# A two-layer mixer and expert kernel: three edits to the order in which rows and weights are loaded and split

## The edit

Three edits. (1) The transfers of `xr` and `yt` at a layer's end are issued by SyncE in place of GpSimd, with the same waits. (2) The first three weight halves are split between the norm tiles in place of after them: the high part of half i after norm tile i, the low part of half t-1 after row tile t-1. In the first projection job the context segment waits for two row tiles, and the latent segment for all six. (3) In layer 2, SyncE issues expert 0's down weights ahead of expert 1's gate and up weights; from the third of them on they wait for the stores of the normed rows and for the router's transposes, whose buffers they overwrite.

```diff
 (SyncE, expert loads of a layer)
                         if late:
                             sp.wait_ge(*W("pair_used", down_pair(e - 1, d) + 1))
+                        elif d == 2:
+                            for i in range(2):
+                                sp.wait_ge(*W(f"xn_out{i}", 16 * len(main) // 2))
+                            sp.wait_ge(*W("u2T_done", len(main)))
                         sp.dma_start(wraw[:, GU + 2 * d:GU + 2 * d + n, 0:D], src[:, 2 * d:2 * d + n, :]).then_inc(
...
                 if L:
                     raw_gate_up(0, False)
+                    raw_down(0, False)
                     raw_gate_up(1, True)
-                    raw_down(0, False)
                     with sp.Fori(2, NE) as e:
                         raw_gate_up(e, True)
                         raw_down(e - 1, True)
                     raw_down(NE - 1, True)
-                    continue
...
+                    sp.wait_ge(*W("pair_used", PAIRS * NE))
+                else:
...
+                    sp.wait_ge(*W("unit_used", UNITS * NE))
+                sp.dma_start(into(xr, 0), part(x1_d, 0)).then_inc(S("xr_in0"), 16)
+                sp.wait_ge(*W("scattered", 32 + 16 * NE))
+                for p in range(len(pairs(main))):
+                    sp.dma_start(into(yt, p), part(y_d, p)).then_inc(S(f"yt_in{p}"), 16)
+                for p in range(1, len(pairs(main))):
+                    sp.dma_start(into(xr, p), part(x1_d, p)).then_inc(S(f"xr_in{p}"), 16)

 (TensorE, first projection job)
                         if i == 0 and kind == "g":
                             pe.wait_ge(*W("act_job", jobs.index(("norm", NT - 1)) + 1))
-                            pe.wait_ge(*W("ul_made", NT))
+                            pe.wait_ge(*W("ul_made", NCT))
                         w_hi, w_lo = split(needed(halves, kind, i))
                         for s in (0, 1) if kind == "xbc" else segs(main):
+                            if i == 0 and kind == "g" and s == 1:
+                                pe.wait_ge(*W("ul_made", NT))

 (ScalarE, norm jobs)
                         if i:
                             rows_high(i - 1)
+                        if i < LEAD:
+                            weights_high(i)
                         if i == NT - 1:
                             rows_high(i)
-                            weights_high(LEAD - 1)

 (VectorE, norm jobs)
                     if t:
                         rows_low(t - 1)
+                    if 1 <= t <= LEAD:
+                        weights_low(t - 1)
                 rows_low(NT - 1)
-                for h in range(LEAD + 2):
+                for h in range(LEAD, LEAD + 2):
                     weights_low(h)

 (GpSimd, end of a layer)
-                pool.dma_start(into(xr, 0), part(x1_d, 0)).then_inc(S("xr_in0"), 16)
-                pool.wait_ge(*W("scattered", 32 + 16 * NE))
-                for p in range(len(pairs(main))):
-                    pool.dma_start(into(yt, p), part(y_d, p)).then_inc(S(f"yt_in{p}"), 16)
-                for p in range(1, len(pairs(main))):
-                    pool.dma_start(into(xr, p), part(x1_d, p)).then_inc(S(f"xr_in{p}"), 16)
```

More of the change, by code:

```diff
@@ L669, in _ @@
                     raw_down(NE - 1, True)
-                    continue
[L671 to L676, removed]
+                    sp.wait_ge(*W("pair_used", PAIRS * NE))
+                else:
+                    load_gate_up(0)
+                    with sp.Fori(1, NE) as e:
+                        load_gate_up(e)
+                        load_down(e - 1)
+                    load_down(NE - 1)
                     sp.wait_ge(*W("h_rows", 3 * NE))
                     load_params(sp, L + 1)
+                    sp.wait_ge(*W("unit_used", UNITS * NE))
+                part = lambda d, p: d[pairs(main)[p][0] * P:(pairs(main)[p][0] + 2) * P, :].rearrange("(t p) n -> p t n", p=P)
+                into = lambda b, p: b[:, pairs(main)[p][0]:pairs(main)[p][0] + 2, :]
+                sp.dma_start(into(xr, 0), part(x1_d, 0)).then_inc(S("xr_in0"), 16)
[4 more added lines that the diff above has]
+                    sp.dma_start(into(xr, p), part(x1_d, p)).then_inc(S(f"xr_in{p}"), 16)
         @block.tensor
@@ L2293, in _ @@
                     pool.dma_start(gpb2[:, st, :], gp_d[L, 1, st, :].partition_broadcast(P)).then_inc(S("gpb_in"), 16)
-                part = lambda d, p: d[pairs(main)[p][0] * P:(pairs(main)[p][0] + 2) * P, :].rearrange("(t p) n -> p t n", p=P)
-                into = lambda b, p: b[:, pairs(main)[p][0]:pairs(main)[p][0] + 2, :]
-                pool.dma_start(into(xr, 0), part(x1_d, 0)).then_inc(S("xr_in0"), 16)
-                pool.wait_ge(*W("scattered", 32 + 16 * NE))
-                for p in range(len(pairs(main))):
-                    pool.dma_start(into(yt, p), part(y_d, p)).then_inc(S(f"yt_in{p}"), 16)
-                for p in range(1, len(pairs(main))):
-                    pool.dma_start(into(xr, p), part(x1_d, p)).then_inc(S(f"xr_in{p}"), 16)
                 for n in range(len(main)):
```

## The computation

```python
for i in range(DEPTH):                       # DEPTH = 2
    u_lat = rms_norm(x, mix_pre_g[i]) * (1.0 + sc1) + sh1
    u_ctx = rms_norm(ctx, mix_pre_g[i]) * (1.0 + csc1) + csh1
    m_lat, m_ctx = token_mixer(u_lat, u_ctx, w_in[i], ..., not last)
    x = x + g1 * rms_norm(m_lat, mix_post_g[i])
    u = rms_norm(x, moe_pre_g[i]) * (1.0 + sc2) + sh2
    x = x + g2 * rms_norm(expert_choice_ffn(u, router_w[i], exp_w_gate[i], exp_w_up[i], exp_w_down[i]), moe_post_g[i])
    ...                                      # the same for ctx, in the first layer only

def expert_choice_ffn(u, router_w, w_gate, w_up, w_down):    # 16 experts, width 1408
    affinity = softmax(u @ router_w)
    gate, idx = top_k(swapaxes(affinity, 1, 2), cap)
    sel = u[idx]
    hdn = silu(sel @ w_gate) * (sel @ w_up)                  # per expert
    out = (hdn @ w_down) * gate
    y = zeros.at[idx].add(out)                               # scattered back to the rows
```

## Where the time went without the edit

| what | value |
|---|---|
| time, median of 3 runs | 3146.18 us (3145.55 to 3148.52) |
| profiled execution, its own time | 3146.51 us |
| its span in the trace | 3144.8 us |
| TensorE busy | 2638.5 us (84%) |
| VectorE busy | 2051.1 us (65%) |
| ScalarE busy | 1364.1 us (43%) |
| GpSimd busy | 462.4 us (15%) |
| GB/s in the six slices of 78.6 us from 2437 to 2909 us | 398, 404, 402, 401, 402, 404 |
| GB/s over the whole span | 244 |
| issue to landing, SyncE, `whalf` from `w_in`, 512 KB, median | 4.0 us |
| issue to landing, SyncE, `wslot` from `w_out`, 1024 KB, median of the 9 from 2270 to 2470 us | 5.1 us |

### One profiled run, no edit

The page is one execution under the profiler, slowest core; times in us unless marked ns, Lnnn a source line. Parts: engine busy times, 40 slices in busy tenths (PEclk is TensorE's granted clock), DMA queues, the critical chain, the costliest instruction groups (busy, mean ns, idle before and its releaser), DMA issues.

```text
span 3144.8 us, 36788 instructions
## 1 busy us (share of the span) xinstructions
PE 2638.5 (84%) x13179; PEld 1798.9 (57%) x13179; DVE 2051.1 (65%) x2372; ACT 1364.1 (43%) x2090; POOL 462.4 (15%) x478
## 2 busy tenths in 40 slices
PE   4999997897858999999996779888894978888773
PEld 3778785666746777777774668765572322222221
DVE  2999997876457998999995799997753211111112
ACT  5221434435647787787884522426352211121111
POOL 0220005530024010000001110025300000000001
PEclk8999999998969999999998899989996999999997
DMA  7764210025567999999997323110347999999996
GB/s 259 240 223 169 66 41 27 14 94 201 192 249 280 384 376 380 377 381 381 376 375 247 102 74 90 47 41 14 122 173 309 398 404 402 401 402 404 403 405 236
DMA packets 257917, 766.99 MB, mean 244 GB/s; under 512 B 19118, under 2 KB 107246, under 8 KB 257806
## 3 DMA queue, kind: packets, MB, share of 16 engines
q1 hardware_dynamic: 232231, 691.61, 58.1%
q0 software_dynamic: 18880, 68.30, 7.0%
q10 hardware_dynamic: 6695, 5.60, 0.5%
HBM read 727.66 MB, written 37.78 MB: 243 GB/s over the span
## 4 chain that ended last, share of the span: by engine, by line
PE 49%; DVE 23%; DMA 11%; SPq 8%; ACT 4%; issue 2%; POOL 0%; DVEq 0%; ACTq 0%; POOLq 0%
PE PS L993 24%; DVE cacc L1720 10%; SPq L659 7%; PE PS L952 6%; PE PS L755 6%; DMA wraw<-in_exp_w_gate 5%; DMA wraw<-in_exp_w_down 4%; PE PS L1040 3%; DVE acc L1672 2%; PE PS L775 2%; PE PS L684 2%; DVE wlow L1688 2%; PE PS L936 1%; SPq L650 1%; PE PS L830 1%
## 5 line engine op out<-in xcount | busy, mean ns | idle before, releaser
L1942 DVE TENSOR_TENSOR wlo<-wr,whi 128x1408 fp32r<-128x1408 f32 (+1 forms) x427 | 593.7, 1456 | 52.6 <-ACT whi L1455 52.6
L1455 ACT CAST whi<-wr 128x1408 fp32r<-128x1408 f32 (+1 forms) x432 | 508.1, 1242 | 43.1 <-PE PS L993 37.7
L1720 DVE SCALAR_TENSOR_TENSOR cacc<-vT,par,cacc 128x783 f32<-128x783 f32 (+1 forms) x464 | 429.2, 925 | 14.2
L1040 PE MATMUL PS<-wraw,selF 128*64 128x512 f32 (+1 forms) x1536 | 346.9, 596 | 94.5 <-DMA wraw<-in_exp_w_up 60.3
L755 PE MATMUL PS<-uhi,whigh 128*128 128x512 f32 (+1 forms) x896 | 319.8, 357 | 42.2 <-DVE wlow L1688 42.1
L755 PE MATMUL PS<-uhi,wlow 128*128 128x512 f32 (+1 forms) x896 | 314.4, 351 | 0.0
L755 PE MATMUL PS<-ulo,whigh 128*128 128x512 f32 (+1 forms) x896 | 314.3, 351 | 0.0
L1040 PEld LDWEIGHTS PS<-wraw,selF 128*64 128x64 f32 x1536 | 108.6, 143 | 324.1 <-issue 197.1
L2016 DVE TENSOR_TENSOR gB<-PS,gB 64x1408 f32<-64x1408 f32 x16 | 25.9, 1616 | 367.8 <-ACT gB L1526 367.8
L2260 POOL TENSOR_TENSOR eps<-masks 128x1 f32<-128x1 f32 x64 | 41.1, 642 | 1359.6 <-DVE idg L1936 979.2
L755 PEld LDWEIGHTS PS<-uhi,whigh 128*128 128x128 f32 x896 | 173.9, 194 | 81.0 <-issue 37.4
(11 more groups left out here) (297 smaller groups left out, 4652.1 us busy)
## 6 DMA issues: line engine op xcount, KB each, us to landing
wr<-in_exp_w_gate SPq DMA_DIRECT2D x128, 704.0 KB, 7.3
wr<-in_exp_w_up SPq DMA_DIRECT2D x128, 704.0 KB, 7.5
wr<-in_exp_w_down SPq DMA_DIRECT2D x176, 512.0 KB, 5.5
wraw<-in_exp_w_gate SPq DMA_DIRECT2D x64, 1408.0 KB, 24.2
wraw<-in_exp_w_up SPq DMA_DIRECT2D x64, 1408.0 KB, 24.5
wraw<-in_exp_w_down SPq DMA_DIRECT2D x80, 1024.0 KB, 21.0
aslot<-in_ada_w SPq DMA_DIRECT2D x44, 1024.0 KB, 8.2
whalf<-in_w_in SPq DMA_DIRECT2D x80, 512.0 KB, 4.0
```

The source lines that it names most:

```text
L1040: m = pe.matmul(dst(kk, b, w), x_[kk], wraw[:, slot + kk, f:f + w], start=first, stop=last[kk])
L1455: act.copy(whi[:, slot, 0:width], wr[:, slot, 0:width]).then_inc(S("hi_made"), 1)
L1720: chain(STT(a, vT[:, j, v0 + k + 1:v0 + k + 1 + vw], tap(k + 1), a, ALU.mult, ALU.add))
L1942: TT(wlo[:, slot, 0:width], wr[:, slot, 0:width], whi[:, slot, 0:width].bitcast(F32), ALU.subtract).then_inc(S("lo_made"), 1)
```

## Timing with the edit

The edit saved 0.55% of the run time.

| kernel | median | runs |
|---|---|---|
| before | 3146.99 us | 3145.55 to 3148.52, 5 runs |
| changed | 3130.59 us | 3126.33 to 3131.90, 5 runs |

The ratio is 0.9945 with a 95% interval of 0.9932 to 0.9959: 16.4 us by the medians, and 12.9 to 21.4 us by the interval. The profiled execution of the changed kernel is its fastest, 3126.33 us with a span of 3124.6 us, so the two traces lie 20.2 us apart, 3.8 us more than the medians.

What follows compares the result with a forecast made beforehand. The prediction took layer 2's expert loop to be bound by its weight transfers, at 398 to 404 GB/s. Its terms, -9 - 8.5 - 1 + 3 = -15.5 us, gave 3130.7 us, 3122 to 3139 eight times in ten.

Steps and rivals of the forecast that it cites:

- the early loads: Expert 0's down weights moved ahead of layer 2's expert loop: 14.3 us of transfers, less 5 us given back, net -9.
- the split in layer 1: In layer 1 the context segment of the projection may start earlier, put at -1 us.
- the end of layer 1: First yt transfer at layer 1's end, 8.93 us and on the path, was to become 3.5 us shorter.
- the largest term: Ahead of layer 2's expert loop, 5.77 MB fetched in idle transfer time shorten it one for one, 14.3 us at 404 GB/s.
- What the early loads give back: Ahead of layer 2's expert loop, sharing engines with y_d's clearing and the first gather, plus a short gap, costs 5 us.
- the first term that missed: The 5 us expected to be lost to shared engines ahead of layer 2's expert loop and a short gap.
- The short gap in the loop: In layer 2's expert loop, expert 2's weights wait for the shifted releases; counted within the 5 us not won.
- The layer ends: First yt transfers at both layers' ends, 8.93 and 10.59 us, shorten by 3.5 and 5 us; net -8.5.
- the second term that missed: The 3.5 us to come off the first yt transfer at the end of layer 1.
- the end of layer 2: First yt transfer at layer 2's end, 10.59 us and on the path, was to become 5 us shorter.
- The split: Splitting first weight halves between norm tiles: projection start -1 us in layer 1, +3 us in layer 2.

## Review

### Why the prediction came out where it did

The forecast was 3130.7 us, with a saving of 15.5; the measured medians are 3130.59 and 16.4. Its agreement to 0.1 us is luck. The forecast started from 3146.18 us, the median before of the first three runs, where five runs gave 3146.99, and the terms missed in opposite directions: read by stages, the early loads were worth 10.9 us in place of 9 and the split in layer 1 2.0 in place of 1, and the end of layer 1 only 2.2 us in place of 3.5. The mechanism that carries the largest term, the bytes moved ahead of the loop, was right.

**The main cause: 5.77 MB of weights moved into idle transfer time ahead of a loop that is bound by transfers.** The prediction said that bytes fetched before layer 2's expert loop shorten it one for one, 14.3 us at 404 GB/s. Shown: without early loads the loop took 695.0, 697.3 and 694.6 us in three kernels, mean 695.6; with all of them early 680.7, 683.1, 681.0 and 681.0 us in four, mean 681.4. That is 14.2 us. In the two windows of 10 us just ahead of the loop the transfers moved 170 and 26 GB/s before, and 417 and 185 in the changed kernel. With 2.10 of the 5.77 MB early it took 691.0 us. The saving follows the bytes. The loop is bound by transfers in both kernels: over it they were busy all the time and moved 394 GB/s, the last two columns of these windows.

```profile
core 0: us, PE busy (x) PEld busy (x) DVE busy (x) ACT busy (x) POOL busy (x), PEclk, DMA share, GB/s
2410.00:3104.00 694.00, 561.35 (x2536) 190.18 (x2535) 121.84 (x186) 127.28 (x157) 40.99 (x59) 0.96 1.00 394
```

```profile
2409.00:3089.80 680.80, 553.48 (x2536) 189.21 (x2536) 121.90 (x186) 127.81 (x158) 41.48 (x61) 0.97 1.00 394
```

The first is of the kernel before, the second of the changed one. With the loads as the only edit the kernel was 7.8 us faster (5.0 to 11.6). What changes hands can be seen 70 us into the loop, in the windows of before and of changed: the transfers run at full rate in both, but TensorE (the first busy time) waited for weights before and worked 15.0 of 20 us, and is not yet short of them in the changed kernel.

```profile
2480.00:2500.00 20.00, 15.04 (x70) 4.42 (x70) 4.85 (x3) 3.94 (x3) 0.00 (x0) 1.00 1.02 402
```

```profile
2480.00:2500.00 20.00, 20.00 (x99) 6.95 (x95) 6.13 (x10) 5.23 (x7) 1.13 (x2) 1.00 1.02 405
```

**What the early loads give back was put at 5 us and is 3.3.** This is the first term that missed. The stage from the first transfer into wraw, the buffer of the loop's weights, to the first product takes 57.8 to 57.9 us without them and 60.8 to 61.6 with them; so by the stages the edit is worth 14.2 - 3.3 = 10.9 us where the prediction had 9. The run times alone, 7.8 us with an interval of 5.0 to 11.6, hold both. The contention was real: the clearing of y_d, the memory into which the results are added, took 12.7 us in place of 10.1 for its first half and 12.2 in place of 5.7 for its second, and landed 54.3 us after the first transfer into wraw (2402.25 - 2347.98) in place of 46.0. But 4.8 us of those 8.3 had been slack: before, the gather was issued only at 51.2 us, after the choice of rows by VectorE; now it is issued at 54.7, 0.4 us after the clearing has landed. These 3.5 us are what is paid, 3.3 of them seen at the first product. The short gap in the loop that the prediction added, where expert 2's weights wait for later releases, did not appear: the loop shrank by the whole 14.2 us. The price was about the same with another transfer disturbed: with the loads held until the clearing was done, the clearing took 5.7 us and the gather 6.9 in place of 3.9, and the kernel's ratio was 0.9946 against 0.9945. With only two of the six loads early the price was nil and the loop gained less, ratio 0.9966. The Trainium skill's page "DMA: Bandwidth & Descriptors", section "Queues, rings and completion order", says that each transfer engine takes turns between the queues it has work for, packet by packet. The traces agree in so far as a software-queue transfer beside SyncE's full queue was slowed, to 12.2 us from 5.7 and to 6.9 from 3.9, with 418 GB/s moved in the first stretch against 275; they do not show the turns themselves.

**The layer ends were put at 3.5 and 5 us and gave 2.2 and 4.9.** The 3.5 us are the second term that missed. The prediction took 5.1 us and a little contention for the first transfer of yt (the experts' results) issued by SyncE, from the median of 1024 KB weight loads; it took 6.7 to 7.8 us in the kernels with this edit, with one or two more yt and one or two xr transfers (the residual rows) in flight beside it, which no run took away. Before, it was 8.9 to 9.4 us at the end of layer 1 and 10.6 at the end of layer 2. That it is shorter with the edit is shown; that SyncE as the issuer is the reason is not. The first xr transfer, issued by GpSimd behind the last scatter, was in flight beside yt before (3106.94 to 3117.90 us at the end of layer 2, where yt ran from 3109.86); SyncE issues it ahead of the scatter, and it had landed, after 4.8 us, before yt was issued. Its 1.05 MB at the 362 GB/s of that stretch would be 2.9 us, an estimate of the most that this can explain of the 3.4 us by which yt became shorter (10.6 to 7.2). Over the five kernels with the edit the end of layer 1, from the last scatter to the first transpose, averages 29.7 us against 31.8 for the three without: 2.1 to 2.2 us. The end of layer 2 falls from 39.8 to 34.9 us on the same averages, near the forecast 5, but by luck: the part that was forecast, from the scatter to ScalarE's first square, gives 3.7 us (15.7 to 12.0 us in the kernels before and changed), and 1.5 us that were not forecast come after the last store has been issued. With this edit alone the kernel was 7.3 us faster.

**The split was put at -1 and +3 and gave -2.0 and +3.2.** Both signs were right, and the gain in layer 1 was twice its size. There the context segment needs only two row tiles and its weight halves are ready earlier, and the first product starts at 58.7 us on average against 60.6. It waited for the low part of a weight half before and for ScalarE's last norm tile in the changed kernel, a wait that the edit left in; what the start would gain without that wait was not tried. In layer 2 only the latent segment runs and needs all six tiles; VectorE is back to back there, and three weight splits ahead of the last row tile push it back: from the first transpose of normed rows to the first product it takes 28.5 us against 25.3. With the split kept to layer 1 it takes 25.4 us. With the split alone the kernel took 1.0005 of the time before (0.9996 to 1.0014).

The stages add up: -14.2 + 3.3 - 2.2 - 4.9 - 2.0 + 3.2 = -16.8 us, against -16.4 measured. The three edits run alone gave 7.8, 7.3 and -1.6 us, in all 13.5, which the interval of 12.9 to 21.4 for the whole change holds. The further 4.4 us by which the changed kernel's profiled execution was shorter lie between layer 2's projection and its first expert load, 587.5 us against 591.9. No single edit gives it: with the down loads, the row transfers or the split alone the stretch took 591.8, 591.2 and 591.5 us. But the four kernels that combine edits took 587.5 to 590.9, mean 589.6, and the four others 591.2 to 591.9, mean 591.6. So some 2 us may belong to the change beyond the sum above, or be the spread of single executions; the cause stays open.

### What to carry to other kernels

In a loop that waits for transfers, what sets its time is the total of bytes still to come when it starts: look for idle transfer time just ahead of it, and move in loads whose buffers are already free. Price the move by what else must pass through the same engines in that time and by how much slack each of those has, not by how much slower it gets. And split a preparation between the tiles of a stage only where the consumer can start on a part of them; where it needs them all, the same work in front of the last tile delays its start, here by 3.2 us. When an edit changes both who issues a transfer and when, a run for each is needed to say which of them helped.

### What the runs showed of the hardware that was not expected

- At the end of layer 2 the first 1024 KB transfer from y_d took 7.0 to 7.8 us in the five kernels where SyncE issued it, and 10.6 us in the three where GpSimd did. The other transfer of yt and the second of xr were in flight beside it in both, the first of xr only in the second case, so the difference is not shown to be the issuer's. The first xr transfer, of the same size and issued by SyncE 8.6 us ahead of yt, landed in 4.8 us. The Trainium skill's page "DMA: Bandwidth & Descriptors", section "Anatomy of one DMA — SWDGE (gpsimd) path", fits 2.0 us plus the bytes at 436 GB/s to one transfer issued by GpSimd, by which 1 MiB would take an estimated 4.4 us. All measured times lie above it, that of the xr transfer, which had the engines nearly to itself, the least.
- From the issue of the last store to the end of the span it took 9.7 us before (3144.8 - 3135.05), and with the row transfers on SyncE 8.2 us (3124.6 - 3116.39); with that edit alone also 8.2, and without it, with the down loads or the split alone, 9.7. The store itself had a median of 2.9 us from issue to landing in both. What the other 1.5 us are was not tried.
- A gather of 64 rows, 256 KB in all, went from 3.9 to 6.9 us where the early down loads were held until the clearing was done and so ran beside it.
